# A three-pass decoder-block kernel: greedy order of the attention's next-tile work, an earlier transposition in the first pass, and zero rows written by two engines

**Trace summary.** The page is one execution under the profiler, slowest core; times in us unless marked ns, Lnnn a source line. Parts: engine busy times, 40 slices in busy tenths (PEclk is TensorE's granted clock), DMA queues, the critical chain, the costliest instruction groups (busy, mean ns, idle before and its releaser), DMA issues. The chain is left out here.

```text
span 2717.4 us, 61358 instructions; the slowest of 8 cores (2705.9 to 2717.4 us)
## 1 busy us (share of the span) xinstructions
PE 2438.1 (90%) x21248; PEld 1790.5 (66%) x21248; DVE 1414.3 (52%) x3176; ACT 1361.4 (50%) x3180; POOL 365.3 (13%) x538
## 2 busy tenths in 40 slices
PE   5799998999998288898998989689999999999998
PEld 3567767767766155665665656467777777777776
DVE  1444444444443355556565565245666555666555
ACT  2444444444442075676676766335555445555444
POOL 2111112111000012221221222100000000000000
PEclk9899999999999589999998999889999999999999
DMA  9986866766415422223222121440110000110000
GB/s 170 123 110 80 93 105 76 102 84 93 93 44 135 121 69 91 64 73 98 66 72 72 56 78 49 139 157 32 56 40 32 32 32 32 51 44 33 32 32 32
DMA packets 227725, 203.44 MB, mean 75 GB/s; under 512 B 133697, under 2 KB 195265, under 8 KB 226400
## 3 DMA queue, kind: packets, MB, share of 16 engines
q1 hardware_dynamic: 153616, 161.66, 20.5%
q0 software_dynamic: 73808, 37.87, 14.2%
HBM read 180.70 MB, written 82.35 MB: 97 GB/s over the span
## 5 line engine op out<-in xcount | busy, mean ns | idle before, releaser
L1303 ACT ACTIVATE s_pe<-psf 128x512 bf16<-128x512 f32 x824 | 441.6, 600 | 216.3 <-PE psf L1226 146.7
L1655 PE MATMUL psf<-s_wdn,s_uT 128*128 128x512 bf16 x1408 | 311.4, 379 | 0.0
L1655 PEld LDWEIGHTS psf<-s_wdn,s_uT 128*128 128x128 bf16 x1408 | 136.5, 98 | 155.7
L427 PE MATMUL psf<-s_AR,s_hTA 128*128 128x512 bf16 x1024 | 233.3, 379 | 0.0
L1728 DVE SCALAR_TENSOR_TENSOR s_t<-psf,s_cw,s_t 128x256 f32<-128x256 f32 x352 | 169.3, 481 | 108.0 <-ACT s_t L1686 104.4
L1643 PE MATMUL psf<-s_hTF,s_AR 128*128 128x256 bf16 x1536 | 201.6, 275 | 13.3 <-DVE s_uT L1736 12.1
L1693 ACT ACTIVATE s_ge<-s_t,s_cb 128x256 f32<-128x256 f32 x352 | 178.8, 508 | 53.3 <-DVE s_t L1729 51.2
L1647 PE MATMUL psf<-s_hTF,s_AR 128*128 128x256 bf16 x1536 | 201.0, 274 | 0.0
L1729 DVE SCALAR_TENSOR_TENSOR s_t<-psf,s_cw,s_t 128x256 f32<-128x256 f32 x352 | 170.2, 484 | 37.8 <-DVE s_t L1728 1.4
L1683 ACT COPY psf<-s_halo 128x2 f32<-128x2 f32 x308 | 50.2, 163 | 262.2 <-PE psf L1643 259.8
L449 PE MATMUL psf<-s_roT,s_wro 128*128 128x256 bf16 x1024 | 134.4, 293 | 52.4 <-DVE s_roT L711 52.4
(11 more groups left out here) (177 smaller groups left out, 4590.2 us busy)
## 6 DMA issues: line engine op xcount, KB each, us to landing
s_xt<-x SPq DMA_DIRECT2D x64, 512.0 KB, 5.6
x_scr<-s_xt SPq DMA_DIRECT2D x32, 512.0 KB, 3.3
s_xt<-x_scr SPq DMA_DIRECT2D x32, 512.0 KB, 5.4
out<-s_osb SPq DMA_DIRECT2D x32, 512.0 KB, 3.0
wup_scr<-w_up POOLq DMA_DIRECT2D x16, 704.0 KB, 17.6
hT_scr<-s_hTA SPq DMA_DIRECT2D x16, 512.0 KB, 12.5
ma_scr<-s_maT SPq DMA_DIRECT2D x16, 512.0 KB, 9.7
s_hTB<-hT_scr SPq DMA_DIRECT2D x32, 256.0 KB, 3.7
```

Source lines behind the costliest of these rows:

```text
L427: ins = eng.matmul(bank[:, :], lhsT=hTs[b][:, kc, cs], rhs=wr[:, kc, col:col + 512], start=(kc == 0), stop=(kc == 7))
L1303: eng.activation(out=pe_[(p - 1) % 7][:], in_=scb[(p - 1) % 3][:, :], func=AF.Exp, scale=0.125).then_inc(s_exp, 1)
L1655: ins = eng.matmul(pd[:, :], lhsT=uT[:, fc, sub * 128:(sub + 1) * 128], rhs=wdn[:, fc, half * 512:(half + 1) * 512], start=(fc == 0), stop ...
```

**Timings so far.**

| what | value |
|---|---|
| time, three runs | 2721.0, 2721.03, 2726.03 us (median 2721.03) |
| the profiled execution | 2718.81 us, its span on the slowest core 2717.4 us |
| mean granted TensorE clock, cores | 0.954 to 0.956 |
| 100 to 850 us, first pass | TensorE busy 693.82 of 750 us, clock 0.97 |
| 900 to 960 us, turn to the attention | TensorE busy 14.25 of 60 us, clock 0.61 |
| 1100 to 1700 us, attention | TensorE busy 538.7 of 600 us, ScalarE 400.2, VectorE 352.7 |
| 1800 to 2700 us, feed-forward | TensorE busy 899.14 of 900 us, clock 1.00 |
| eight 128x256 matmuls of the query projection, attention | 1.03 to 1.04 us in most places |

**Task.**

```python
h = rmsnorm(x, norm_mix)
rq, rk, rv, rg, nq, kcr, vcr, ks, vs, kw, vw, ngate, ga, gb = split(h @ w_in)
y_a = retention(rq, rk, rv, rg) @ w_ret_o          # 4 heads, chunks of 128, group norm, swish gate
y_b = nsa(nq, kcr, vcr, ks, vs, kw, vw, ngate) @ w_nsa_o
x = x + (sigmoid(ga) * y_a + sigmoid(gb) * y_b) @ w_out
x = x + conv_ffn(rmsnorm(x, norm_ffn))             # gated, causal depthwise conv of width 3
out = rmsnorm(x, norm_final)
```

**Modification.** In `b_order` the share done of the two side kinds is multiplied by AHEAD: by 0 for the next tile's beginning, by 1 for the last tile's end. In the first pass the order of the fill labels of a tile is changed. At the start of the attention the zero rows of the keys are written by VectorE for sequence 1 and by GpSimd for sequence 0, after what TensorE's first wait needs; the loads that do not touch the zeros no longer wait for them, and the small constant loads change places.

```diff
-            fill += [("key", t, 0), ("key", t, 1), ("val", t, 0)]
-            if 1 <= t < NTL - 1:
-                fill += [("xn", t + 1, 0), ("xn", t + 1, 1)]
-            ya = [("ya", t - 1, cc) for cc in range(4)] if t >= 1 else []
+            fill += [("key", t, 0), ("val", t, 0), ("val", t, 1)]
             if t >= 1:
                 fill += [("rot", t - 1, 1)]
-
-            fill += [("val", t, 1)] + ya[0:1]
+            fill += [("key", t, 1)]
             new = project(t + 1) if 1 <= t < NTL - 1 else []
-            fill += new[0:1] + ya[1:3] + new[1:2] + ya[3:4] + [("ga", t, 0)] + new[2:]
-            fill += [("ga", t, 1), ("rot", t, 0), ("ga", t, 2), ("ga", t, 3)]
+            if new:
+                fill += [("xn", t + 1, 0), ("xn", t + 1, 1)]
+
+            ya = [("ya", t - 1, cc) for cc in range(4)] if t >= 1 else []
+            fill += ya[0:1] + new[0:1] + ya[1:3] + new[1:2] + ya[3:4] + [("ga", t, 0)] + new[2:] + [("ga", t, 1)]
+            fill += [("rot", t, 0), ("ga", t, 2), ("ga", t, 3)]
...
-                elif kind == "val" and lab[2] == 1:
+                elif kind == "key" and lab[2] == 1:
...
+        AHEAD = (1.0, 0.0, 1.0)
...
-                    pick = min(soon, key=lambda x: did[x[0]] / total[x[0]])
+                    pick = min(soon, key=lambda x: did[x[0]] / total[x[0]] * AHEAD[x[0]])
...
+                    pe.wait_ge(s_kz[s], 1)
                     pe.wait_ge(s_ks[s], 16 * 12)
...
-            for s in range(NSEQ):
-
-                eng.memset(KWT[s][0][64:96, :], 0.0)
-                eng.memset(KWT[s][1][0:64, :], 0.0)
-                eng.memset(KST[s][1][32:64, :], 0.0)
             for k in range(2):
                 ins = eng.memset(SELB[k][:], 0.0)
             ins.then_inc(s_zero, 1)
+            eng.memset(KWT[1][0][64:96, :], 0.0)
+            eng.memset(KST[1][1][32:64, :], 0.0)
+            eng.memset(KWT[1][1][0:64, :], 0.0).then_inc(s_kz[1], 1)
...
+            pool.settle(eng.memset(KWT[0][0][64:96, :], 0.0))
+            pool.settle(eng.memset(KST[0][1][32:64, :], 0.0))
+            eng.memset(KWT[0][1][0:64, :], 0.0).then_inc(s_kz[0], 1)
...
-                eng.dma_start(out=KT[s][g][AROW[g], :], in_=self.cd["c_kaug"]).then_inc(s_ks[s], 16)
...
             halves(hTs[0], self.hT_scr, 0, s_h[0])
+            eng.dma_start(out=cmask[0:127, :], in_=self.cd["c_cmask"]).then_inc(s_c, 16)
             sp.wait_ge(s_zero, 1)
             positions(0)
-            eng.dma_start(out=cmask[0:127, :], in_=self.cd["c_cmask"]).then_inc(s_c, 16)
-            for dst, src in ((caus, "c_caus"), (far, "c_far"), (impB, "c_impB")):
+            for dst, src in ((impB, "c_impB"), (caus, "c_caus"), (far, "c_far")):
...
+                sp.wait_ge(s_kz[s], 1)
+                for g in range(2):
+                    for KT in (KWT, KST):
+                        eng.dma_start(out=KT[s][g][AROW[g], :], in_=self.cd["c_kaug"]).then_inc(s_ks[s], 16)
```

More of the change, by code:

```diff
@@ L325, in pass_a @@
                 fill += [("sq", t + 1, 0), ("sq", t + 1, 1)]
-            fill += [("key", t, 0), ("key", t, 1), ("val", t, 0)]
-            if 1 <= t < NTL - 1:
+            fill += [("key", t, 0), ("val", t, 0), ("val", t, 1)]
+            if t >= 1:
+                fill += [("rot", t - 1, 1)]
+            fill += [("key", t, 1)]
+            new = project(t + 1) if 1 <= t < NTL - 1 else []
+            if new:
                 fill += [("xn", t + 1, 0), ("xn", t + 1, 1)]
             ya = [("ya", t - 1, cc) for cc in range(4)] if t >= 1 else []
-            if t >= 1:
-                fill += [("rot", t - 1, 1)]
-            fill += [("val", t, 1)] + ya[0:1]
-            new = project(t + 1) if 1 <= t < NTL - 1 else []
-            fill += new[0:1] + ya[1:3] + new[1:2] + ya[3:4] + [("ga", t, 0)] + new[2:]
-            fill += [("ga", t, 1), ("rot", t, 0), ("ga", t, 2), ("ga", t, 3)]
+            fill += ya[0:1] + new[0:1] + ya[1:3] + new[1:2] + ya[3:4] + [("ga", t, 0)] + new[2:] + [("ga", t, 1)]
+            fill += [("rot", t, 0), ("ga", t, 2), ("ga", t, 3)]
             core = []
@@ L1128, in pass_b @@
         s_act, s_dve = self.sem("a_act"), self.sem("a_dve")
-        s_c, s_zero = self.sem("a_c"), self.sem("a_zero")
+        s_c, s_zero, s_pool = self.sem("a_c"), self.sem("a_zero"), self.sem("a_pool")
+        s_kz = [self.sem(f"a_kz{i}") for i in range(NSEQ)]
         s_h = [self.sem(f"a_h{i}") for i in range(3)]
@@ L1429, in pool_body @@
         def pool_body(eng):
-            pool = Lane(eng)
+            pool = Lane(eng, s_pool)
+            pool.settle(eng.memset(KWT[0][0][64:96, :], 0.0))
+            pool.settle(eng.memset(KST[0][1][32:64, :], 0.0))
+            eng.memset(KWT[0][1][0:64, :], 0.0).then_inc(s_kz[0], 1)
             for lab in order:
```

**Outcome.** New time over old: 0.9886, so faster.

Four runs of the changed kernel on the chip that timed the kernel before took 2689.18, 2690.34, 2695.18 and 3069.03 us, those of the kernel before 2721.0, 2721.03, 2726.03 and 2771.41 us. The ratio of the rest is **0.9886, 95% interval 0.986 to 0.9911**. With 2720 us for the kernel before, as in all conversions here, that is 31 us less (24 to 38).

A forecast was written before the change was run, and what follows sets the result against it. TensorE was taken to bound all three passes, so only its waits counted: 2721 - 30 (first pass) - 12 (turn) - 25 (attention) = 2654, stated as 2656 us, range 2610 to 2705.

The forecast's parts named there:

- The attention, forecast -25 us: Attention: choosing the blocks early hides its wait and regains some clock, less new waits for position rows; net -25 us.
- 35 us for position rows: Attention: compressed scores come forward and need position rows; TensorE stands 2 to 3 us per tile, 35 us in all.
- that wait should go: Attention: the choice of blocks, 57.1 us in 15 waits, taken early has the main products behind it and stops costing.
- something more comes back: Attention: after the block-choice wait TensorE runs at the lower clock, eight matmuls 1.91 us against 1.04; unsized extra gain.
- The landing of the rows: Attention: position rows were estimated to need 3 us to land, after four loads taking 2.74 us to issue.
- The first pass, forecast -30 us: First pass: the 52.4 us wait for transposed retention output nearly goes; net 2 us in each of 15 tiles.
- some 1 to 2 us: First pass: new wait of the next tile's transpose, since xn now comes after the state update on VectorE.
- The turn, forecast -12 us: Start of the attention: six zero fills leave TensorE's and the loads' path, about 13 us; -12 as later loads queue.
- The last pass: Feed-forward pass: TensorE has no waits to speak of there, so its time stays unchanged.
- The way to a slower kernel that was named: Attention rows 6 us or more late per tile, +90 us; first-pass gain lost; near 2742 us; chance of slower 0.08.

**Why the prediction came out twice as large as the gain.**

Forecast was 2656 us, 65 us less; measured was 31 us less, a ratio of 0.9886 (0.986 to 0.9911). The direction was right. Two of the three parts of the change gave the gain, and the third gave nothing.

**The main cause of the outcome.** The kernel is faster because TensorE waits less in the first pass (18.5 us of it, by the median of the cores; with the first pass's order put back alone the kernel took 18 us more) and starts the attention earlier (15.9 us; with the attention's start put back alone, 13 us more). The new order of the attention, taking the next tile's beginning at once, adds nothing: with the proportional order put back alone the kernel took 0.9861 of the time before, not slower than the changed kernel, and the stretch from the first query product to the last output product is 838.3 us before and 838.9 after. The order does hide the choice of blocks (57.1 us of waits become 10.9), but it asks for position rows before they have landed. With a third query buffer, so that these rows come a tile earlier, the kernel took 0.9769 of the time before, 32 us less than the changed kernel; the same buffer under the proportional order gave nothing (0.9869).

**The attention, forecast -25 us, measured 0.** This is the step that failed, and the largest miss. It was a sum of a gain of 57 us and a little more for the clock, against 35 us for position rows.

The gain was wrong: with the position rows out of the way the new order is worth 27 us, not 57. What failed in the forecast are the phrases "that wait should go" and "something more comes back". Of the wait 10.9 us stay, in nine pieces of up to 2.1 us, and the small waits for the other engines grew by 12 to 18 us (transposed output from 1.3 to 4.8 us, the sum of the branches from 0.9 to 3.9, the merge from 2.9 to 4.1 and so on), so that some 30 us are left of the 57. And of the clock nothing came back. While the position rows were waited for, TensorE's idle time in the attention fell by 14.6 us and the same products took 16.6 us longer. With these rows out of the way the products took as long as under the proportional order, 714.6 against 714.8 us, although 45 us of waits for the choice of blocks were gone. Why the small waits came, perhaps because the next tile's pieces are used up early and no longer stand between the score products, was not tried.

The cost of position rows came out at the figure forecast, and that was luck. The two orders with and without the third buffer put it at 31 to 34 us, but the forecast had TensorE stand 2 to 3 us in each of 15 tiles. It stood 17.0 us in ten waits, 14.6 of them in four tiles, 3.2 to 4.1 us each; in the others it stood 0.64 us or less. In these four tiles SyncE issues two large weight loads just ahead of the position rows, and they hold 23.7 of the 28.0 us that the third buffer gave on one core, 13.0 of it waiting and 10.7 slower products (clock 0.94 instead of 1.00). The landing of the rows, put at 3 us without a row for it, ended TensorE's wait 1.5 to 2.0 us after the last issue in the other tiles and 2.7 to 3.8 us after it in the four. The tile from which the forecast read its times was one of the four: between the query projection at 1235.38 us and the position rows at 1237.68 us stands this line of the kernel before.

```profile
1236.43 1.16 SPq L1503 DMA_DIRECT2D s_AR<-wup_scr  x2
```

**The first pass, forecast -30 us, measured -18.5.** The mechanism was the one foretold: the wait of 52.4 us for the transposed retention output fell to 3.1, and the next tile's transpose took up a new one for the normalised rows behind the state update. That new wait was put at "some 1 to 2 us", and what was left at 2 us a tile. It is 2.5 us, 34.5 us in 14 tiles, so the net of the two waits is 14.8 us. On the slowest core the pass became 15.5 us shorter, 9.4 of it idle time (waits for loads in its first 100 us took back 3) and 6.2 shorter busy time. The work ahead of the transpose on VectorE (two updates of 0.75 us together, 1.42 us of statistics, and an xn of 1.28 us) was there to be added up, and was not. With the normalisation moved ahead of the update alone the wait is gone and the kernel took 0.9687 of the time before, 54 us less than the changed kernel, 49 of them in the first pass.

**The turn, forecast -12 us, measured -13 to -16.** The zero fills left the path, and TensorE's first wait fell from 19.4 to 5.9 us. That the loads keep their length was nearly right too: from the first query product to the first score product it was 51.7 us and is 49.3.

**The last pass** was left at no change, and took 1.4 us less; in the other kernels it differs by up to 2.5 us from the kernel before.

The way to a slower kernel that was named, position rows 6 us or more late in each tile, did not come: the longest of the ten waits for them from 970 us on was 4.1 us. In the attention's second tile there is one of 6.5 us, which the kernel before had too, with 7.1 us.

**What to carry to other kernels.**

A wait that is hidden by doing its work earlier is exchanged for whatever that work itself waits for; before moving it, follow its inputs back, to the buffer that a load has to wait for and to the loads issued ahead of it. Read the time of such a load in several tiles: here four tiles differed from the rest. When one wait per tile is left of two, look at the order of VectorE's queue around it and take it out as well: here the first move earned 18 us, and a second of two labels 54. And price a wait by TensorE's busy time too, with and without it, because the products behind it can run at the lower clock: in the four tiles with the long waits for position rows it was 0.94, and 1.00 without them.

**What was not expected of the hardware.**

A wait of about 2.5 us, once in each first-pass tile, cost more than itself: without it the pass's idle time was 36.7 us shorter and the busy time of the same 6,536 products 10.9 us, at a mean granted clock of 0.98 instead of 0.97. In the attention, fewer idle microseconds went with more busy ones: 14.6 less and 16.6 more at the same mean clock of 0.93, so the mean clock alone does not tell what the lower clock costs. Presumably it matters how much work falls into it.

The position rows, four small loads, let TensorE go on 1.5 to 2.0 us after their last issue in attention tiles without weight loads just ahead, and 2.7 to 3.8 us after it in the four tiles with two weight loads ahead. At the turn their issue took 9.51 us instead of 2.74, they were issued by 877.12 us and TensorE went on at 893.31 us, 16 us later, while large loads of keys were issued behind them from 880 us on. What held them was not tried.
